# Hybrid decoder block on eight cores: later taps of the keys' convolution, a shorter first chunk, and another order on ScalarE

### What does this kernel compute?

```python
dn_qkv = jax.nn.silu(causal_dwconv(dn_qkv, dn_conv_w[l]))
...
def step(S, xs):
    q_i, k_i, u_i, w_i, g_i, a_i = xs
    v_new = u_i - jnp.einsum('bhcd,bhde->bhce', w_i, S)
    o_i = (jnp.einsum('bhcd,bhde->bhce', q_i * jnp.exp(g_i)[..., None], S)
           + jnp.einsum('bhcs,bhse->bhce', a_i, v_new))
    g_last = g_i[..., -1]
    S = (S * jnp.exp(g_last)[..., None, None]
         + jnp.einsum('bhcd,bhce->bhde', k_i * jnp.exp(g_last[..., None] - g_i)[..., None], v_new))
    return S, o_i
...
S0 = jnp.zeros((B, H, dk, dv), jnp.float32)
_, o = lax.scan(step, S0, xs)
...
x = x + mixed @ w_out[l]
n2 = rmsnorm(x, norm2_w[l])
u = causal_dwconv(n2 @ ffn_w_up[l], ffn_conv_w[l])
gate, up = jnp.split(u, 2, axis=-1)
x = x + (jax.nn.silu(gate) * up) @ ffn_w_down[l]
return rmsnorm(x, norm_f_w)
```

### What was edited?

The taps of the keys' convolution for the first half of the frame start one slot later, those for the second half two slots later; what is placed by them (the query's taps, the keys' SiLU, a weight split on GpSimd) moves with them. In the first chunk the state is zero, so `ks0`, `r0` and the clearing of S go: `vn0` takes the scaled values `vb` directly, and S is set by a copy. In every slot ScalarE runs the recurrence's step before the attention's, where it ran it after.

```diff
--- before.py
+++ after.py
@@ -72,7 +72,8 @@
 HALF_DONE = {(u, half): t for (u, half, k), t in zip(PARTS, PART_SLOT) if k == 7}
 OWN_SLOT = 11
 CONV_START = {(u, half): HALF_DONE[u, half] + 1 for u in (DN_V, DN_K) for half in (0, 1)}
-CONV_START[DN_K, 0] += 3
+CONV_START[DN_K, 0] += 4
+CONV_START[DN_K, 1] += 2
 FIRST_OWN_SLOT = HALF_DONE[DN_K, 1] + 1
 Q_CONV = max(FIRST_OWN_SLOT + 1, CONV_START[DN_K, 1] + DN_TAPS)
 
@@ -95,8 +96,8 @@
         act += [f"P{level}", f"K{level}"]
         dve += [f"X{level}", f"Y{level}"]
     for n in range(8):
-        pe += [f"ks{n}", f"vn{n}", f"ds{n}"]
-        dve += ["s_init"] * (n == 0) + [f"r{n}"] + [f"s{n}"] * (n < 7)
+        pe += [f"ks{n}"] * (n > 0) + [f"vn{n}", f"ds{n}"]
+        dve += [f"r{n}"] * (n > 0) + [f"s{n}"] * (n < 7)
         act += [f"vn{n}"]
     pe += ["ss"]
     act += ["sqo", "lno", "ero"]
@@ -315,7 +316,7 @@
                     made.append(U)
             return made
 
-        LOW_SLOT = {SB_K: LEVEL_SLOT, DN_V: HALF_DONE[DN_V, 1] + 1, DN_K: CHUNK_SLOT + 14, SB_V: HALF_DONE[SB_V, 1] + 1}
+        LOW_SLOT = {SB_K: LEVEL_SLOT, DN_V: HALF_DONE[DN_V, 1] + 1, DN_K: CONV_START[DN_K, 1] + 5, SB_V: HALF_DONE[SB_V, 1] + 1}
 
         def low_splits_at(h, t):
 
@@ -627,15 +628,18 @@
                     mm = pe.matmul(dbank[1][:, chunk(q)], X[:, chunk(q)], R[:, chunk(q)], start=True, stop=True)
                 mm.then_inc(delta_products, 1)
             n, part = chunk_at(t)
-            if part == 0:
-                pe.wait_ge(delta_vec, step(h, D_DVE, f"s{n - 1}" if n else "s_init"))
+            if part == 0 and n:
+                pe.wait_ge(delta_vec, step(h, D_DVE, f"s{n - 1}"))
                 pe.matmul(dbank[1][:, chunk(0)], ck[:, chunk(n)], S[:, :], start=True,
                           stop=True).then_inc(delta_products, 1)
             if part == 1:
-                pe.wait_ge(delta_vec, step(h, D_DVE, f"r{n}"))
                 if n == 0:
+
+                    pe.wait_ge(delta_vec, step(h, D_DVE, f"Y{LEVELS - 1}"))
                     pe.wait_ge(delta_act, step(h, D_ACT, f"K{LEVELS - 1}"))
-                pe.matmul(dbank[1][:, chunk(1)], Y[:, chunk(n)], rr[:, :], start=True,
+                else:
+                    pe.wait_ge(delta_vec, step(h, D_DVE, f"r{n}"))
+                pe.matmul(dbank[1][:, chunk(1)], Y[:, chunk(n)], rr[:, :] if n else vb[:, chunk(0)], start=True,
                           stop=True).then_inc(delta_products, 1)
             if part == 2:
                 pe.wait_ge(delta_act, step(h, D_ACT, f"vn{n}"))
@@ -827,16 +831,18 @@
                 old, _ = to_next(Ys[(level - 1) % 2][:, T // 2:T], level, 1, Ys[level % 2])
                 v.tensor_tensor(there, old, change, ALU.subtract).then_inc(delta_vec, 1)
             n, part = chunk_at(t)
-            if part == 0:
-                if n == 0:
-                    v.memset(S[:, :], 0.0).then_inc(delta_vec, 1)
+            if part == 0 and n:
                 v.wait_ge(delta_products, step(h, D_PE, f"ks{n}"))
                 v.scalar_tensor_tensor(out=rr[:, :], in0=dbank[1][:, chunk(0)], scalar=col(NBEG, n),
                                        in1=vb[:, chunk(n)], op0=ALU.mult, op1=ALU.add).then_inc(delta_vec, 1)
             if part == 2 and n < TB - 1:
                 v.wait_ge(delta_products, step(h, D_PE, f"ds{n}"))
-                v.scalar_tensor_tensor(out=S[:, :], in0=S[:, :], scalar=col(EGLAST, n),
-                                       in1=dbank[1][:, chunk(2)], op0=ALU.mult, op1=ALU.add).then_inc(delta_vec, 1)
+                if n == 0:
+
+                    v.tensor_copy(S[:, :], dbank[1][:, chunk(2)]).then_inc(delta_vec, 1)
+                else:
+                    v.scalar_tensor_tensor(out=S[:, :], in0=S[:, :], scalar=col(EGLAST, n),
+                                           in1=dbank[1][:, chunk(2)], op0=ALU.mult, op1=ALU.add).then_inc(delta_vec, 1)
             if t == NORM_SLOT + 1:
                 v.wait_ge(delta_act, step(h, D_ACT, "sqo"))
                 v.scalar_tensor_tensor(out=o_dn[:, h, :], in0=dbank[0][:, O0:2 * P], scalar=dnw[:, :],
@@ -1297,8 +1303,8 @@
                     split_hi(act, 4)
                     for h in range(HEADS):
                         for t in range(first_slots(h)):
+                            act_delta(act, h, t)
                             act_attn(act, h, t)
-                            act_delta(act, h, t)
                             if h < HEADS - 1:
                                 act_project(act, h + 1, t)
                             for U in splits_at(h + 1, t):
```

### Where does the old version spend its time?

The page is one execution under the profiler, slowest core; times in us unless marked ns, Lnnn a source line. Parts: engine busy times, 40 slices in busy tenths (PEclk is TensorE's granted clock), DMA queues, the critical chain, the costliest instruction groups (busy, mean ns, idle before and its releaser), DMA issues. The chain is left out here.

```text
span 864.8 us, 14805 instructions; the slowest of 8 cores (859.6 to 864.8 us)
## 1 busy us (share of the span) xinstructions
PE 835.4 (97%) x5672; PEld 709.4 (82%) x5672; DVE 562.6 (65%) x1307; ACT 374.6 (43%) x894; POOL 259.7 (30%) x219
## 2 busy tenths in 40 slices
PE   6998999999999999999999999999978999999997
PEld 5787878887887788788878877887878899999996
DVE  5772875678386747847783876578353523588886
ACT  7547333643644283445437343733543320333233
POOL 8041332142223313320431332142201100255553
PEclk9998999999999999999999999999998999999999
DMA  8431220030104003000401030030047638799992
GB/s 249 147 99 49 50 73 26 24 102 22 50 1 122 25 26 97 27 25 25 122 1 50 23 100 25 26 98 1 1 112 233 196 126 278 261 305 311 326 318 96
DMA packets 21845, 91.85 MB, mean 106 GB/s; under 512 B 3088, under 2 KB 4368, under 8 KB 16016
## 3 DMA queue, kind: packets, MB, share of 16 engines
q1 hardware_dynamic: 21776, 90.92, 33.2%
HBM read 90.38 MB, written 0.52 MB: 105 GB/s over the span
## 5 line engine op out<-in xcount | busy, mean ns | idle before, releaser
L355 PE MATMUL psum<-n_hi,w_hi 128*128 128x512 f32 x512 | 227.8, 445 | 5.7 <-DVE n_lo L1314 3.7
L355 PE MATMUL psum<-n_hi,w_lo 128*128 128x512 f32 x512 | 203.3, 397 | 0.0
L355 PE MATMUL psum<-n_lo,w_hi 128*128 128x512 f32 x512 | 202.9, 396 | 0.0
L355 PEld LDWEIGHTS psum<-n_hi,w_lo 128*128 128x128 f32 x512 | 96.8, 189 | 23.2
L355 PEld LDWEIGHTS psum<-n_hi,w_hi 128*128 128x128 f32 x512 | 97.9, 191 | 19.3 <-DVE n_lo L1314 6.7
L355 PEld LDWEIGHTS psum<-n_lo,w_hi 128*128 128x128 f32 x512 | 98.1, 192 | 10.4
L860 POOL TENSOR_TENSOR scratch<-scratch,level_mask 128x512 f32<-128x512 f32 x32 | 41.5, 1298 | 205.0 <-DVE scratch L766 101.9
L304 POOL TENSOR_TENSOR w_lo<-w_raw,w_hi 128x1024 fp32r<-128x1024 f32 x30 | 71.9, 2396 | 79.3 <-ACT w_hi L298 79.3
L337 PE MATMUL psum<-n_own,wo 128*128 128x130 f32 (+1 forms) x640 | 81.9, 282 | 6.2 <-DMA wo<-w_own 4.3
L337 PEld LDWEIGHTS psum<-n_own,wo 128*128 128x128 f32 x640 | 78.5, 197 | 7.9 <-DMA wo<-w_own 4.6
L1547 PEld LDWEIGHTS psum<-scratch,ring 128*128 128x128 f32 x704 | 81.8, 190 | 2.0 <-issue 0.4
(11 more groups left out here) (277 smaller groups left out, 1524.8 us busy)
## 6 DMA issues: line engine op xcount, KB each, us to landing
ring<-w_tail SPq DMA_DIRECT2D x45, 1024.0 KB, 7.0
wo<-w_own SPq DMA_DIRECT2D x40, 512.0 KB, 7.6
w_raw<-w_frame SPq DMA_DIRECT2D x32, 512.0 KB, 3.7
scratch<-x_t SPq DMA_DIRECT2D x16, 256.0 KB, 9.5
x_own<-x_t SPq DMA_DIRECT2D x1, 520.0 KB, 14.4
nfw<-norm_f SPq DMA_DIRECT2D x1, 512.0 KB, 4.2
out<-scratch SPq DMA_DIRECT2D x2, 256.0 KB, 2.1
taps<-ffn_conv SPq DMA_DIRECT2D x1, 66.0 KB, 4.8
```

What stands on the lines that cost most here:

```text
L355: mm = pe.matmul(frame_bank(U, half), w[U % 2][:, k, :], a[:, k, halves(half)], start=(k == 0 and j == 0), stop=(k == KB - 1 and j == 2))
```

### How long did it take before?

| what | value |
|---|---|
| time, median of 3 runs | 867.2 us (866.85 to 931.86) |
| the profiled execution's own time | 866.53 us |
| its span on the slowest core | 864.8 us |
| spans of the eight cores | 859.6 to 864.8 us |
| TensorE (PE) busy | 835.4 us, 97% |
| VectorE (DVE) busy | 562.6 us, 65% |
| ScalarE (ACT) busy | 374.6 us, 43% |
| GpSimd (POOL) busy | 259.7 us, 30% |

### What was expected?

TensorE was taken as the bound, busy 80.55 of 81.00 us in one head. From 867.2 us, less 6 (first chunk and ScalarE order) and 1.5 (taps), near 860; predicted 860.5 us, 8 in 10 between 856 and 865.5.

### Did it help?

Faster: a run takes 0.71% less time than it did.

The changed kernel takes 0.9929 of the time of the kernel before, 95% interval 0.9906 to 0.9951: about 6 us less (4 to 8 us).

A forecast was written before the change was run, and what follows sets the result against it.

The forecast's parts named there:

- TensorE sets the pace, so a wait removed moves the end: Middle heads: TensorE is busy 80.55 of 81.00 us a head, so shortening its waits or products shortens the kernel.
- one for one: On TensorE: each wait or product shortened or removed moves the end equally, as the projection behind follows without slack.
- The first chunk and the order of ScalarE: Each head: zero-state product gone 0.25 us, no wait for rr 0.3, vnew copy before sigmoid 0.3; some 6 us in all.
- the wait of 0.39 us for `vnew`: TensorE's weight load behind ScalarE's 0.59 us sigmoid: with the copy first it should all but go, 0.3 us a head.
- the wait of 0.4 us of the multiplying part: Put to the first chunk's rr, 0.18 us late on the weight load; its removal was part of 0.3 us a head.
- The taps: Keys' convolution taps on VectorE: moving them later shortens waits for rr, 0.2 us a head net, 1 to 2 us in all.
- The feared tap ahead of the fourth `rr`: First half's taps a slot later free the third chunk's rr but put a tap ahead of the next; net 0.2 us a head.
- the 8.4 us of waits for `rr` in five heads: TensorE's waits for VectorE's rr before the change: 25 cases, 1.7 us a head, against 1.9 us for vnew.
- No cost by the later SiLU of the keys: Keys' silu ready two slots, some 3 us, later but still ten slots ahead of its reader, so no cost.
- The slower way: Taps of 0.74 us delay rr and S, 0.3 us in four more slots a head; ScalarE holds scans; near 873 us.

### Why the forecast time was right, and most of its sum wrong

The forecast was 860.5 us (856 to 865.5). The changed kernel took 860.5 to 861.4 us, 0.9929 of the kernel before (0.9906 to 0.9951). The main cause is not the one forecast: it is that the keys' taps left the places where VectorE owed `rr` to TensorE, together with a ScalarE order that takes back most of the lateness this brings. These two alone cut the period of a head from 78.31 to 77.56 us; the whole change to 77.50 us.

- **TensorE sets the pace, so a wait removed moves the end.** Right as to the engine. TensorE is busy for 467.3 of 469 us over six heads, and the core's span fell by 5.0 us, 4.84 of them in six head periods. But "one for one" holds only until the next late operand: this is where the sum went wrong.
- **The first chunk and the order of ScalarE: forecast 0.85 us a head, 6 us in all.** This step failed. The effects are there in the trace: the zero-state product and the wait for `rr` gone (`vn0` 0.22 us earlier), the wait of 0.39 us for `vnew` gone (`ds0` 0.44 us earlier). Yet the next product, which needs S, ends only 0.03 us earlier. VectorE is evicting the next head's keys until then, and the copy to S stands behind. With the shorter chunk and the new order but the taps in their old places the period was 78.27 us, 0.04 under the kernel before, and the time 0.9999 of it. I had followed TensorE's waits one by one and not asked what VectorE was doing when the result of the shortened chain reached it. One term was also misread: the wait of 0.4 us of the multiplying part, which I had put to the first chunk's `rr`, belongs to the fifth chunk's, behind a tap; in the first chunk only the weight load waited, 0.18 us.
- **That the eviction takes the first chunk's gain back** was shown by moving it behind the copy to S: the weight load's wait of 0.69 us for S went, one of 0.85 us for the next `rr` came, and the period stayed at 77.50 us. The eviction costs the same at either of these two places.
- **The taps: forecast 0.2 us a head, 1 to 2 us in all.** The later taps alone gave 0.27 us a head and 2.1 us, near the forecast, but as the rest of larger terms. In the third chunk `vn` gained 0.37 us and in the fifth 0.63, as no tap stood ahead of their `rr` (the third chunk's had also taken 1.55 us beside GpSimd, against 0.74 without it); the S update ahead of the fifth, free of a tap too, gave 0.26; a query tap ahead of the seventh `rr` cost 0.18; and the fourth chunk lost 0.78 on ScalarE. The feared tap ahead of the fourth `rr` cost nothing. I had the 8.4 us of waits for `rr` in five heads before me and took an eighth of them.
- **No cost by the later SiLU of the keys.** This step failed too. For its reader it holds: the keys' transposes of heads two to eight start without a wait. But its sigmoid waits on ScalarE for the later tap (1.26 us with the later taps alone), and what stands behind it in program order is late: a weight split of 1.04 us, with the old order also the attention's copy of 0.58 us, and then `vnew` of the fourth chunk, with TensorE's weight load waiting 0.93 us.
- **What I had not seen at all: taps and order depend on each other.** With the new order that wait is 0.46 us, and the fourth chunk loses 0.30 instead of 0.78 us. The later taps alone gave 0.27 us a head; the change with the old order 0.33; taps and new order 0.75. The order's worth, 0.48 us a head, is thus in the fourth chunk, not in the first, where I had put it. Moving the weight split behind that copy instead, with the old order and the whole first chunk, removed the wait and gave 1.04 us a head, at 0.992 of the kernel before.
- **The slower way,** taps ahead of later `rr` and S in four more slots, happened in one place only, the seventh chunk, at 0.2 us instead of the 1.5 us a head of that scenario. ScalarE did not hold up the scans: the first two start 49.79 and 51.89 us behind the head's mark before, 49.81 and 51.85 after.

That the total came out right is luck in part: a term too large by 0.8 us a head (0.85 against 0.04) stood beside one too small by 0.55 (0.2 against the 0.75 of taps and order together). Left open: the weight split was not tried later together with the new order and the shorter chunk, nor the two halves of the taps apart; and how much of the third chunk's gain is the tap's new place, and how much that it no longer runs beside GpSimd, no run separates.

### What carries over to other kernels?

A wait that is removed on the bounding engine is worth only the distance to the next operand that is late; follow the result one product further and see which engine then owes it, and what that engine has ahead of it in program order. Two engines that serve the bound one have to be moved together: a step that leaves a busy place on VectorE pushes its successor on ScalarE into another. And where all parts of a change act on one chain, their worth need not be a sum (here 0.27 and 0.04 us apart, 0.81 together): time the parts alone and in pairs, by a period that repeats within one trace, before crediting any of them.

### What did the hardware show that I had not expected?

VectorE lost 28 us of busy time without losing as much work. Most of it is in instructions that took longer while GpSimd ran: over the six heads the query's taps took 21.4 us before and 6.2 after, the keys' 31.4 and 26.7, together 20 of the 22 us that went there. Kernel before, in the timeline of one head: GpSimd's weight split, and two taps of the query of 130 columns, which read two operands from SBUF:

```profile
294.92 2.40 POOL L304 TENSOR_TENSOR w_lo<-w_raw,w_hi 128x1024 fp32r<-128x1024 f32 x1
...
295.29 2.58 DVE L350 SCALAR_TENSOR_TENSOR nq<-pre_q,cwt,nq 128x130 f32<-128x130 f32 x2
```

and the instructions on that tile over six heads, kernel before and changed kernel (ns, least, median, most):

```profile
L350 DVE SCALAR_TENSOR_TENSOR nq<-pre_q,cwt,nq x18: 353/1031/2190, 215.8 to 610.7; 128x130 f32<-128x130 f32 x18
```

```profile
L351 DVE SCALAR_TENSOR_TENSOR nq<-pre_q,cwt,nq x18: 341/344/347, 216.1 to 608.4; 128x130 f32<-128x130 f32 x18
```

An instruction of 0.34 us took up to 2.19 us, and the pair was done 0.55 us after GpSimd's. The change moved these taps to where GpSimd is idle (in the third head they overlap its work by 0.01 us, against 3.1 us before). The keys' tap of the third chunk, 1.55 us beside GpSimd's product of 1.09 us and 0.74 us without it, looks like the same thing, and there it stood ahead of an `rr` that TensorE waited for. Instructions that read one operand from PSUM were not stretched: the S update at 293.72 took 0.35 us in the middle of a GpSimd product of 1.28 us that had begun at 293.67, and the other S updates and `rr` of that head that ran beside GpSimd took 0.34 or 0.35 us as well.

The Trainium skill, page "SBUF — State Buffer", section "SBUF: two separate sides", says that VectorE and GpSimd share a pair of SBUF ports under an exclusive lock, that a VectorE instruction with two SBUF inputs needs it against a GpSimd instruction that reads SBUF, and that whoever starts second blocks for the whole of the other's instruction. The trace agrees: the two taps together took 2.58 us beside a GpSimd instruction of 2.40 us, and 0.34 us each without one.

For the query's taps the stretching cost nothing that the product ends show (`ks5` and `vn5` are both 1.0 us earlier in the changed kernel): TensorE had the attention's output product of 1.95 us to do meanwhile. Busy time saved on an engine that is not the bound one is no measure of a gain: 22 us of VectorE's went in the same six heads in which the time fell by 4.8 us.
